# Squares of two tiles added by VectorE in the state-space norm, and a third of the next projection between the two sums

## The diff under test

Each pair of squared tiles is added by VectorE (`pair`), and TensorE sums the two added tiles instead of the four squares. The waits of the squares on their two buffers are fitted to this. The first third of the second projection of the next group (after the last group, the first half of the second early gate) is moved from behind the sums to between them.

```diff
--- before.py
+++ after.py
@@ -309,7 +309,7 @@
         rowexp_ok, cd_ok = s("rowexp"), s("c_decay")
         h_ok, y1_ok = s("h"), s("y1")
         b_ok, exp_ok, xst_ok = s("btok"), s("exp"), s("xst")
-        u_ok, sq_ok, norm_sum, rooted, yf_ok, stored = s("u"), s("sq"), s("normsum"), s("rooted"), s("yf"), s("stored")
+        u_ok, sq_ok, paired, norm_sum, rooted, yf_ok, stored = s("u"), s("sq"), s("paired"), s("normsum"), s("rooted"), s("yf"), s("stored")
         dchain = s("dve_chain")
 
         zf = z[:, :, :].rearrange("p f t -> p (f t)")
@@ -394,10 +394,11 @@
 
         @block.tensor
         def _(pe):
-            def project(g, t):
+            def project(g, t, js=range(3)):
 
                 W.wait(pe, g, 10, t)
-                for j, (a, b) in enumerate(THIRDS):
+                for j in js:
+                    a, b = THIRDS[j]
                     if (g, t) == (0, 0) and j < 2:
                         pe.sem_inc(proj_ok, 1)
                         continue
@@ -408,10 +409,11 @@
                     gemm(nc, bank(3 * (t % 2) + j, b - a), W.hi[:, t % 2], W.lo[:, t % 2],
                          lambda k: u_hi[:, k, a:b], lambda k: u_lo[:, k, a:b]).then_inc(proj_ok, 1)
 
-            def early_gate(i):
+            def early_gate(i, hs=(0, 1)):
 
                 W.wait(pe, GROUPS - 1, 10, 10 + i)
-                for h, (a, b) in enumerate(HALVES):
+                for h in hs:
+                    a, b = HALVES[h]
                     gemm(nc, bank(2 * i + h), W.hi[:, i % 2], W.lo[:, i % 2],
                          lambda k: u_hi[:, k, a:b], lambda k: u_lo[:, k, a:b]).then_inc(fill_mm, 1)
 
@@ -460,7 +462,7 @@
                         cumulate()
                     if g == 0 and t == 5:
                         turn_back()
-                    project(g, t)
+                    project(g, t, (1, 2) if g and t == 1 else range(3))
 
                 def front(c):
                     a, b = chunk_cols(c)
@@ -541,15 +543,20 @@
                     project(g + 1, 0)
                 else:
                     early_gate(0)
-                for f in range(4):
-                    pe.wait_ge(sq_ok, g * 4 + f + 1)
+                for i in range(2):
+                    if i == 1 and more:
+                        pe.wait_ge(cb_ok, g * 8 + 8)
+                        project(g + 1, 1, (0,))
+                    elif i == 1:
+                        early_gate(1, (0,))
+                    pe.wait_ge(paired, g * 2 + i + 1)
                     for h in range(2):
-                        last = nc.tensor.matmul(bank(7 - h), K.ones[:, :], sq[:, f % 2, 512 * h:512 * (h + 1)],
-                                                start=(f == 0), stop=(f == 3))
+                        last = nc.tensor.matmul(bank(7 - h), K.ones[:, :], sq[:, i, 512 * h:512 * (h + 1)],
+                                                start=(i == 0), stop=(i == 1))
                     last.then_inc(norm_sum, 1)
                 if not more:
                     for i in range(1, EARLY - 1):
-                        early_gate(i)
+                        early_gate(i, (1,) if i == 1 else (0, 1))
 
             project(0, 0)
             groups(pe, one)
@@ -652,9 +659,11 @@
                     if f == 2 and more:
                         take(g + 1, 0)
                     act.wait_ge(u_ok, g * 4 + f + 1)
-                    if f >= 2:
-                        act.wait_ge(norm_sum, g * 4 + f - 1)
-                    nc.scalar.activation(sq[:, f % 2], feats[:, f, META:L], ACT.Square).then_inc(sq_ok, 1)
+                    if f == 2:
+                        act.wait_ge(paired, g * 2 + 1)
+                    if f == 3:
+                        act.wait_ge(norm_sum, g * 2 + 1)
+                    nc.scalar.activation(sq[:, (0, 1, 1, 0)[f]], feats[:, f, META:L], ACT.Square).then_inc(sq_ok, 1)
                 def early_gate(i):
                     for h in range(2):
                         act.wait_ge(fill_mm, 2 * i + h + 1)
@@ -666,7 +675,7 @@
 
                 if not more:
                     early_gate(0)
-                act.wait_ge(norm_sum, g * 4 + 4)
+                act.wait_ge(norm_sum, g * 2 + 2)
                 for h in range(2):
                     nc.scalar.activation(rms[:, 512 * h:512 * (h + 1)], bank(7 - h), ACT.Sqrt, scale=1.0 / 512,
                                          bias=K.eps[:, 0:1]).then_inc(rooted, 1)
@@ -819,6 +828,11 @@
                                sm[:, g, 3, c].unsqueeze(2).to_broadcast([P, HG, 64]), ALU.mult))
                     dve.wait_ge(st_ok, g * 8 + c + 1)
                     tt(state[:, c % 2], state[:, c % 2], bank(7), ALU.add).then_inc(h_ok, 1)
+
+                def pair(i):
+
+                    dve.wait_ge(sq_ok, g * 4 + 2 * i + 2)
+                    tt(sq[:, i], sq[:, i], sq[:, 1 - i], ALU.add).then_inc(paired, 1)
 
                 def skip(c):
 
@@ -861,6 +875,9 @@
                 for f in range(4):
                     dve.wait_ge(zsilu, g * 4 + f + 1)
                     tt(feats[:, f, META:L], feats[:, f, META:L], z[:, f], ALU.mult).then_inc(u_ok, 1)
+                    if f == 2:
+                        pair(0)
+                pair(1)
                 dve.wait_ge(rooted, g * 2 + 4)
                 ch.link(nc.vector.reciprocal(rms[:, :], rms[:, :]))
                 dve.wait_ge(sq_ok, g * 4 + 4)
```

## The program it belongs to

```python
def gated_group_rmsnorm(y, z, g):
    u = (y * jax.nn.silu(z)).astype(jnp.float32)
    shp = u.shape
    u = u.reshape(shp[:-1] + (SSD_GROUPS, shp[-1] // SSD_GROUPS))
    u = u * lax.rsqrt(jnp.mean(u * u, axis=-1, keepdims=True) + EPS)
    return (u.reshape(shp) * g.astype(jnp.float32)).astype(y.dtype)
```

## Baseline

| what | value |
|---|---|
| time, median of 3 | 3027.75 us |
| the profiled execution, its own time | 3025.17 us |
| its span | 3023.4 us |
| PE busy | 2867.5 us (95%) |
| DVE busy | 1750.0 us (58%) |
| ACT busy | 1076.0 us (36%) |
| POOL busy | 900.3 us (30%) |
| mean granted clock of TensorE | 0.975 |

### Profiler output for the unedited kernel

How to read it: one execution, slowest core, us unless ns; L and a number is a source line. 1 busy time by engine, 2 the same in 40 slices (tenths; PEclk the granted TensorE clock), 3 DMA queues, 4 the chain that set the end, 5 groups by cost and what they waited for, 6 DMA issues and landing times. The chain is left out here.

```text
span 3023.4 us, 39216 instructions
## 1 busy us (share of the span) xinstructions
PE 2867.5 (95%) x15416; PEld 2128.3 (70%) x15416; DVE 1750.0 (58%) x2606; ACT 1076.0 (36%) x1763; POOL 900.3 (30%) x531
## 2 busy tenths in 40 slices
PE   6999999999997999999999989979999999998898
PEld 5879797977876777777767867656666655554677
DVE  5786868684112344444452134767667777787366
ACT  4342525252101233333231012356666544343132
POOL 2233333232662111111103325432212232130355
PEclk7999999999998999999999999989999999999899
DMA  4232414135331111111122234310111101111624
GB/s 159 60 79 70 84 64 91 63 77 206 122 118 64 39 48 50 50 50 50 43 94 95 91 110 164 123 48 15 49 42 51 45 35 55 55 46 62 235 90 112
DMA packets 114358, 242.02 MB, mean 80 GB/s; under 512 B 8832, under 2 KB 52608, under 8 KB 114176
## 3 DMA queue, kind: packets, MB, share of 16 engines
q1 hardware_dynamic: 64720, 179.22, 18.0%
q10 hardware_dynamic: 49456, 60.30, 6.8%
HBM read 195.38 MB, written 44.11 MB: 79 GB/s over the span
## 5 line engine op out<-in xcount | busy, mean ns | idle before, releaser
L135 POOL TENSOR_SCALAR w_hi<-w_raw 128x1024 fp32r<-128x1024 f32 x212 | 245.7, 1159 | 1563.2 <-ACTq L1308 525.0
L79 PE MATMUL psum<-u_hi,w_hi 128*128 128x512 f32 (+2 forms) x1728 | 628.7, 364 | 12.5 <-PEq L46 5.1
L80 PE MATMUL psum<-u_lo,w_hi 128*128 128x512 f32 (+2 forms) x1728 | 615.1, 356 | 0.0
L81 PE MATMUL psum<-u_hi,w_lo 128*128 128x512 f32 (+2 forms) x1728 | 612.5, 354 | 0.0
L137 POOL TENSOR_TENSOR w_lo<-w_raw,w_hi 128x1024 fp32r<-128x1024 f32 x212 | 539.9, 2547 | 17.7
L79 PEld LDWEIGHTS psum<-u_hi,w_hi 128*128 128x128 f32 x1728 | 327.3, 189 | 67.2 <-issue 25.5
L81 PEld LDWEIGHTS psum<-u_hi,w_lo 128*128 128x128 f32 x1728 | 327.3, 189 | 33.1
L80 PEld LDWEIGHTS psum<-u_lo,w_hi 128*128 128x128 f32 x1728 | 327.4, 189 | 31.4 <-issue 1.0
L79 PE MATMUL psum<-h_hi,w_hi 128*128 128x512 f32 x640 | 278.2, 435 | 17.7 <-DVE h_lo L1787 9.9
L81 PE MATMUL psum<-h_hi,w_lo 128*128 128x512 f32 x640 | 254.7, 398 | 0.0
L80 PE MATMUL psum<-h_lo,w_hi 128*128 128x512 f32 x640 | 253.9, 397 | 0.0
(11 more groups left out here) (385 smaller groups left out, 5232.7 us busy)
## 6 DMA issues: line engine op xcount, KB each, us to landing
w_raw<-in_w_all SPq DMA_DIRECT2D x212, 512.0 KB, 3.6
sums_rows<-s_acs ACTq DMA_DIRECT2D x32, 512.0 KB, 8.7
a_strips<-in_strips SPq DMA_DIRECT2D x12, 960.0 KB, 7.1
f_decay<-s_nc SPq DMA_DIRECT2D x16, 520.0 KB, 5.4
s_y<-conv_out ACTq DMA_DIRECT2D x16, 512.0 KB, 2.9
yo_raw<-s_y ACTq DMA_DIRECT2D x8, 1024.0 KB, 9.3
x_tok<-in_x SPq DMA_DIRECT2D x8, 512.0 KB, 8.2
s_xT<-xT SPq DMA_DIRECT2D x8, 512.0 KB, 4.9
```

What stands on the lines that cost most here:

```text
L79: nc.tensor.matmul(out, w_hi[:, k], a_hi, start=(k == 0 and first), stop=False)
L80: nc.tensor.matmul(out, w_hi[:, k], a_lo, start=False, stop=False)
L81: return nc.tensor.matmul(out, w_lo[:, k], a_hi, start=False, stop=(k == kk - 1 and final))
L135: self.nc.gpsimd.tensor_scalar(self.hi[:, r], self.raw[:, r], 1.0, 1.0, ALU.mult, ALU.mult).then_inc(self.hi_done, 1)
```

## Expected

TensorE was taken to bound the kernel at the hand-overs. Four groups of 3.45 us give 13.8 us; with stores perhaps holding back a microsecond in the last, the sum is 13.3 us: 3014.5 us, range 3012 to 3020.

## Measured

About level: a run takes 0.33% less time than it did.

The changed kernel takes 3018.57 us (median of 6, 3014.87 to 3019.91) against 3028.3 us of the kernel before, run beside it: 0.9967 of its time, 95% interval 0.9957 to 0.9977, so some 10 us (7 to 13) less. The profiled execution took 3019.91 us, with a span of 3018.1 us and a mean granted clock of 0.973.

What follows compares the result with a forecast made beforehand.

Steps and rivals of the forecast that it cites:

- half the sum matmuls: At each hand-over, 8 of 16 TensorE matmul records go, worth about 3.45 us; four groups give 13.8 us.
- The moved third: One third of a projection, 3.86 us, placed between the sums; TensorE does it in either place.
- the forecast of the add's end: Between the sums, squares 2 and 3 and their add need about 3.3 us, ending about when the third does.
- The adds on VectorE: Two added VectorE adds of about 1.16 us each, done in its idle time before the reciprocal.
- The norm's chain: Behind the sums, VectorE's chain keeps its place within half a microsecond, while the projections come 3.45 us earlier.
- the weights of the fourth projection: Split at 253.5 us, wanted by TensorE at about 255.4 us, so nothing of the saving is given back.
- partial stalls of 1 to 2 us a group: TensorE stalling partially in each group, held likelier than the 3030 us case: 3018 to 3021 us.
- its strongest way to a slower kernel: Second add slow beside GpSimd's split, norm chain 4 us later, fourth projection's weights stall TensorE: about 3030 us; slower 0.02.
- The last group: The stage leaves at 724.43 us; the norm's stores may hold back a microsecond of the saving there.

## Afterwards

### Why the prediction was right, and where its sizes were off

The prediction was 3014.5 us (3012 to 3020), faster. Measured was 3018.57 us, 0.9967 times the kernel before (0.9957 to 0.9977), some 10 us less where 13.3 were forecast.

Measured and forecast agree on the mechanism, and the number came in 4 us above the forecast. A hand-over is the place between two groups (and behind the last) where the sums over the squares stand, and the third is the piece of the next group's second projection that the change put between the two sums.

**The main cause: half the sum matmuls, with TensorE never idle in between.** The prediction said that TensorE bounds the kernel at the hand-overs, that eight of sixteen matmul records of 0.43 us go, and that 3.45 us a group come through to the end. The distance from the first to the second hand-over fell from 154.73 to 151.28 us, exactly that, and from the second to the third by 3.19 us. With the adds and the order of the change kept, and only each sum issued twice, the distance was 154.73 us again and the kernel took 1.0009 (0.9999 to 1.0018) times the time before. With the moved third alone and the sixteen records kept, it took 1.0008 (0.9999 to 1.0017). So the gain is the count of matmuls and nothing in the order by itself. The Trainium skill's page "FP8 and Floating Point Precision" says under "TensorE Precision Notes" that true FP32 takes four passes through the array. This case's trace agrees roughly: one FP32 matmul of 512 columns is two records, 0.86 us from start to start, 3.7 times the 0.23 us of a matmul of 512 columns on the split operands.

**The moved third is the other half of it.** The prediction said that the second add would end about when the third does, and that TensorE would not wait. The add ended at 236.36 us and the third at 236.87. That the forecast of the add's end was right (5.01 us behind the start of the sums, 231.2 + 3.3 - 229.44 = 5.1 by the prediction's terms) is partly luck, as two errors cancel: the prediction let the squares of both last tiles wait for the first sum, while the first of them needs only the first add and began 1.1 us earlier; and the add took 0.8 us longer than its price. Without the third in between, the kernel took 3034.1 us, 1.0024 times the kernel before: TensorE stood idle 3.13 us at three hand-overs and 2.52 us at the last, which eats most of the 3.45, and at two of the four its clock then fell. With four unused matmuls in that idle time the clock stayed at full level at all four and the kernel took 0.9994 (0.9984 to 1.0004) times the time before. The prediction had put no price on leaving the third where it was, so the clock was no part of its sum.

**The adds on VectorE.** They were priced at 1.16 us each. The first took 1.23 us and the second 1.94 us, the latter beside GpSimd's split of the weights (232.87 to 235.27 us). The Trainium skill's page "SBUF — State Buffer", section "SBUF: two separate sides", says that a VectorE operation with two SBUF inputs and a GpSimd operation that reads SBUF use one shared pair of ports, and that the later one blocks until the other is done. The trace agrees: the add ended 1.09 us after the split did, about its own length; it took 1.94 us at three hand-overs and 1.28 us at the last, where it began at 689.59 us, ahead of the split's subtraction, and there the subtraction took 3.24 us instead of 2.40. The 0.7 us fell into the slack under the third and cost nothing.

**The norm's chain (root, reciprocal, products, stores) stays in place.** Forecast within half a microsecond: the reciprocal started 8.74 us behind the beginning of the sums instead of 8.36, so 0.38 us later.

**Nothing is given back by the weights of the fourth projection.** Forecast slack: 1.9 us (weights at 253.5, wanted at 255.4 us). TensorE did not wait for them. At the second and third hand-over the slack was some 1.9 us, as forecast. At the first it was 1.3 us: the weights came 25.1 us behind the start of the sums (24.1 before), 0.4 us of it from the later reciprocal and 0.7 us from ScalarE's issue of the four stores, which took 4.58 instead of 3.91 us there, and TensorE wants them at 26.4. The prediction held 3018 to 3021 us likelier by partial stalls of 1 to 2 us a group than a slower kernel; the 3018.57 us measured lie in that span, but the trace has no such stall, so the number does not speak for them. The prediction called a stall there its strongest way to a slower kernel, at 3030 us if the chain came 4 us later. With two thirds moved, which delays the chain by 3.8 us, TensorE stalled 1.87 us at each hand-over and the kernel took 3023.8 us, 0.9989 (0.998 to 0.9998) of the time before: the mechanism exists, but the kernel stays on the faster side: about 3 us of the 10 are left. The stalls are 5.6 us of the 8.5 us that the traced stage is longer; for the rest the trace shows the clock at its lower level once more in each of three groups, which fits the 0.7 to 1.1 us a group and was not tried by itself.

**The last group is the term that was mis-sized.** The sum took 0.5 us off for the stores at the stage's exit. The exit cost 1.6 us: TensorE waited 1.90 us for the next stage where it had waited 0.32. The stores as its cause fit every trace (4.2 to 4.4 us from the issue of the last store to the next stage wherever TensorE waited 1.8 to 2.1 us, 6.5 us wherever it waited 0.3), but were not tried by themselves. The stage as a whole gained 12.0 us of the 13.3 forecast. The remaining 2 us between that and the difference of the medians lie inside the interval of 7 to 13 us and have no cause shown; the code outside the stage, equal in all kernels, scattered by 4.8 us among seven profiled executions.

### What to carry to other kernels

When TensorE is the bound, moving a reduction's first additions to an idle engine is worth about the matmuls that go, but only with independent TensorE work put where it would wait for those additions: here the same halving brought 10 us less with such work and 7 us more without. Place as much as covers the wait and no more, since what is put ahead of a chain delays that chain: a second third put there cost 5 us by the medians and 8.5 us of the traced stage. Ask at the end of a stage what leaves last: here 1.6 us of the saving on TensorE ended at an exit that, by the rows, waits for stores.

### What the runs showed of the hardware

The clock of TensorE can fall after a short idle time in the middle of dense work. With the pairs added and nothing between the two sums, TensorE had two records in 3 us (0.62 us busy), after which the granted clock read 0.55 over the next 3 us, nearly all of them at the lower of its two levels, and 1.00 again a few us later. It happened at the second and third of four hand-overs of one execution and not at the first, which had the same idle time, so such an idle time costs its own 3.1 us and sometimes some 1 us behind it (the sum's four records took 2.93 and 3.37 us instead of 1.98 us, and the matmuls after them were slow too). Four useless matmuls in that idle time kept the clock at 1.00 and made the kernel faster, 0.9994 times the kernel before instead of 1.0024. The Trainium skill's page "TensorE: Matmul & The Clock Gate", section "What's actually happening", says that the clock is gated by how busy the engine has recently been. The trace agrees as far as the clock fell at a hand-over only with the idle time in it, and not with the fillers; why it fell at two of the four hand-overs and not at the others is open.
